# Seven more 1024 x 1024 x 1024 products turned from dense matmuls into seven block products of eight, accumulated in three PSUM banks

## The diff under test

- Products 1 to 7 are made with `Pair`: two output tiles from 28 matmuls (7 products of 4) in place of 32. `Split` makes four sums of 128x512 per pair of input tiles on VectorE; GpSimd makes four sums of weight blocks per pair.
- All pairs, those of the feed-forward too, now use three PSUM banks, X, Y and Z, of the two alternating groups. Products are accumulated on top of each other in a bank, and VectorE or ScalarE reads an intermediate state between them (`copy`, `u2`, `u3`, `c22`). The product order becomes 1, 3, 2, 4, 5, 6, 7. The same three banks serve the next pair.
- Gates (sigmoid, silu, gelu) are computed from staged half tiles. In the spatial gating, v is made in two halves of its columns, all frames for each; only the first u pair stands between v and the mixing; the product of u, mixing and gate is kept in v's layout.
- The embedding products `p @ w_ple` are all made first and staged in `D`, ahead of the gate.

```diff
 class Split:
-    def sums(self, c, dve, k, signal):
+    def first(self, c, dve, k, signal):
         ch.done(dve.tensor_tensor(self.T1[k], self.B12[k], self.B11[k], ALU.subtract))
         ch.wait()
-        ch.done(dve.tensor_tensor(self.T2[k], self.B22[k], self.T1[k], ALU.subtract))
+        ch.done(dve.tensor_tensor(self.T2[k], self.B22[k], self.T1[k], ALU.subtract), signal)
+
+    def second(self, c, dve, k, signal):
+        ch = c.dve_chain
         ch.done(dve.tensor_tensor(self.T3[k], self.B22[k], self.B12[k], ALU.subtract))
         ch.wait()
         ch.done(dve.tensor_tensor(self.T4[k], self.B21[k], self.T2[k], ALU.subtract), signal)
...
 class Pair:
-    ORDER = (("A11", "B11"), ("A12", "B21"), ("S2", "T2"), ("S3", "T3"), ("S1", "T1"), ("A22", "T4"), ("S4", "B22"))
+    PRODUCTS = {1: ("A11", "B11"), 2: ("A12", "B21"), 3: ("S2", "T2"), 4: ("S3", "T3"), 5: ("S1", "T1"), 6: ("A22", "T4"), 7: ("S4", "B22")}
+    ORDER = (1, 3, 2, 4, 5, 6, 7)
+    BANKS = {1: "X", 2: "X", 3: "Y", 4: "Y", 6: "Y", 5: "Z", 7: "Z"}
...
+    def pieces(self, pe):
+        for n in self.ORDER:
+            if n == 1:
+                start_group(c, pe, self.g)
+                block_ready(c, pe, self.b)
+            elif n == 2:
+                pe.wait_ge(c.pair_copied, self.p + 1)
+            elif n == 4:
+                pe.wait_ge(c.pair_read, 3 * self.p + 1)
+            elif n == 5:
+                start_group(c, pe, self.g + 1)
+            elif n == 6:
+                block_ready(c, pe, self.b + 1)
+                pe.wait_ge(c.pair_read, 3 * self.p + 2)
+            elif n == 7:
+                pe.wait_ge(c.pair_read, 3 * self.p + 3)
...
+    def add_all(self, dve, a, b, scale=None):
+        lo, hi = slice(0, BANK), slice(BANK, SEQ)
+        self.u2(dve)
+        self.c11_add(dve, a[:, lo], scale)
+        self.add(dve, a[:, hi], self.c.pair_u, scale)
+        self.add(dve, b[:, lo], self.c.pair_t, scale)
+        self.u3(dve)
+        self.add(dve, b[:, hi], self.c.pair_v, scale)
+        self.c22(dve, b[:, hi], b[:, hi])
+        self.c21(dve, b[:, lo], b[:, lo])
+        self.c12(dve, a[:, hi], a[:, hi])
...
 def s5_gate_phase(c, t):
+    def tensor(pe):
+        pe.wait_ge(c.s5_y_gelu, HALF)
+        for pair in units + outs:
+            pair.tensor(pe)
...
     def vector(dve):
+        for m in range(HALF):
+            gated(m)
+        dve.wait_ge(c.s5_y_done, S5_C)
+        for k in range(HALF):
+            gated(HALF + k)
+            if k == 2:
+                dve.wait_ge(c.s5_y_stored, 16 * S5_T * S5_C)
+            ys.first(c, dve, k, c.pair_ready)
+            ys.second(c, dve, k, c.pair_ready)
...
 def sgu_phase(c, t, normed):
     def tensor(pe):
-        for i in range(TT):
-            product_tc(c, pe, g_v + i, [b_v + m for m in range(KT)], h, i, normed if i == 0 else None)
-        for m in range(KT):
-            product_ct(c, pe, g_u + m, [(b_u + m, KT, P)], h)
+        for n, g in enumerate(g_v):
+            h, first = n // (TT // 2), 2 * (n % (TT // 2))
+            out = start_group(c, pe, g)
+            wide = c.ring[:, 4 * h:4 * h + 4, :].rearrange("p s (k n) -> p s k n", n=P)
+            for i in range(2):
+                for k in range(KT):
+                    last = pe.matmul(out[:, i * BANK:(i + 1) * BANK], c.B[:, k, (first + i) * P:(first + i + 1) * P],
+                                     wide[:, :, k, :], start=(k == 0), stop=(k == KT - 1))
+        us[0].tensor(pe)
...
+        for pair in us[1:] + gates + outs:
+            pair.tensor(pe)
...
     def vector(dve):
+            if n == len(g_v) - 1:
+                for k in range(HALF):
+                    hs.second(c, dve, k, c.pair_ready)
+            for i in (first, first + 1):
+                stat(i, h)
+            if not h:
+                hs.first(c, dve, n, c.pair_ready)
+                continue
...
...
 def mix_phase(c, t, aside):
     def vector(dve):
+        for k in range(HALF):
+            xs.first(c, dve, k, c.pair_ready)
+        for k in range(HALF):
+            xs.second(c, dve, k, c.pair_ready)
+        for i, pair in enumerate(pairs):
+            pair.add_all(dve, c.X[:, 2 * i + 1, :], c.X[:, 2 * i, :], ALPHA)
...
 def ff_phase(c, t, normed, aside):
     def tensor(pe):
-        for what, m, g, b in steps:
-            if what == "gate":
-                product_ct(c, pe, g, [(b, KT, P)], [c.X[:, k, :] for k in range(KT)], normed if m == 0 else None)
-            else:
-                product_ct(c, pe, g, [(b, 2, P)], [pT[:, k, :] for k in range(2)])
...
+        for m in range(KT):
+            product_ct(c, pe, g_ple + m, [(b_ple[m], 2, P)], [pT[:, k, :] for k in range(2)])
+        for pair in gates + [p[3] for p in pairs]:
             pair.tensor(pe)
```

More of the change, by code:

```diff
@@ L1041, in tensor @@
[L1041 to L1047, removed]
+    HALF = KT // 2
+    lo, hi = slice(0, BANK), slice(BANK, SEQ)
+    y, gate, sig = c.B, c.C, c.D
+    parts = lambda a, n: [a[:, (HALF * n + k) * BANK:(HALF * n + k + 1) * BANK] for k in range(HALF)]
@@ new lines, in s5_gate_phase, with gpsimd @@
+    for i in range(HALF):
+        outs.append(residual_pair(c, t["s5_w_out"][0], i, gs,
+                                  gs.needs(c, ready + 2 * HALF + 1, 3, ready + 2 * HALF + 2,
+                                       lambda k: (c.pair_ready, ready + 2 * HALF + 3 * k + 1)) if i == 0 else ()))
+    sums = Sums(c)
+    def tensor(pe):
+        pe.wait_ge(c.s5_y_gelu, HALF)
+        for pair in units + outs:
+            pair.tensor(pe)
+    def gpsimd(pool):
+        for pair in units + outs:
+            pair.pool(pool)
@@ new lines, in scalar @@
+    def scalar(act):
+        bias = c.vec["s5_b_glu"]
+        for i, pair in enumerate(units):
+            a, b = i, HALF + i
+            pair.copy(act)
+            pair.c11(act, sig[:, a, lo], ACT.Sigmoid, bias=bias[:, a:a + 1])
+            taken(c, act, pair.g)
+            act.activation(sig[:, b, :], sig[:, b, :], ACT.Sigmoid, bias=bias[:, b:b + 1]).then_inc(c.pair_staged, 1)
+            taken(c, act, pair.g + 1)
+            act.activation(sig[:, a, hi], sig[:, a, hi], ACT.Sigmoid, bias=bias[:, a:a + 1]).then_inc(c.pair_staged, 1)
+        square_pairs(c, act, outs, sums)
@@ L1049, in vector, with gated @@
     def vector(dve):
         ch = c.dve_chain
-        for m in range(KT):
+        def gated(m):
             dve.wait_ge(c.s5_y_gelu, m + 1)
             ch.done(dve.tensor_tensor(gate[:, m, :], gate[:, m, :], y[:, m, :], ALU.mult))
-        for m in range(KT):
-            taken(c, dve, g0 + m)
-            ch.wait()
-            ch.done(dve.tensor_tensor(gate[:, m, :], gate[:, m, :], sig[:, m % 2, :], ALU.mult), c.s5_gated)
-        add_to_residual(c, dve, g0 + KT, sums)
-    phase = Phase(tensor=tensor, scalar=scalar, vector=vector)
+        for m in range(HALF):
+            gated(m)
@@ new lines, in vector @@
+        dve.wait_ge(c.s5_y_done, S5_C)
[5 more added lines that the diff above has]
+            ys.second(c, dve, k, c.pair_ready)
+        for i, pair in enumerate(units):
+            a, b = i, HALF + i
+            pair.u2(dve)
+            pair.u3(dve)
+            dve.wait_ge(c.pair_c11, pair.evicted)
+            ch.wait()
+            ch.done(dve.tensor_tensor(gate[:, a, lo], gate[:, a, lo], sig[:, a, lo], ALU.mult))
+            pair.c22(dve, sig[:, b, hi])
+            pair.c21(dve, sig[:, b, lo])
+            pair.c12(dve, sig[:, a, hi])
+            dve.wait_ge(c.pair_staged, pair.staged + 1)
+            ch.wait()
+            ch.done(dve.tensor_tensor(gate[:, b, :], gate[:, b, :], sig[:, b, :], ALU.mult), c.pair_ready)
+            dve.wait_ge(c.pair_staged, pair.staged + 2)
+            ch.wait()
+            ch.done(dve.tensor_tensor(gate[:, a, hi], gate[:, a, hi], sig[:, a, hi], ALU.mult))
+            gs.first(c, dve, i, c.pair_ready)
+            gs.second(c, dve, i, c.pair_ready)
@@ L1061, in s5_gate_phase, with residual_pair, square_pairs, squares @@
+        residual_sums(c, dve, outs, sums)
+    phase = Phase(tensor=tensor, scalar=scalar, vector=vector, gpsimd=gpsimd)
     phase.sums = sums
     return phase
+def residual_pair(c, w, i, x, need=(), kt=0):
+    b, g = add_pair(c, columns(c, w, P * (2 * i + 1), 1, kt) + columns(c, w, P * 2 * i, 1, kt))
+    return Pair(c, b, g, x, need)
+def square_pairs(c, act, pairs, sums):
+    def squares(i):
+        for n in range(2):
+            taken(c, act, pairs[i].g + n)
+            sums.square(act, 2 * i + n)
+    for i, pair in enumerate(pairs):
+        pair.copy(act)
+        if i:
+            squares(i - 1)
+    squares(len(pairs) - 1)
@@ L1065, in add_to_residual, with residual_sums @@
+def residual_sums(c, dve, pairs, sums):
+    for i, pair in enumerate(pairs):
+        pair.add_all(dve, c.X[:, 2 * i + 1, :], c.X[:, 2 * i, :])
+        for m in (2 * i - 2, 2 * i - 1):
+            if m >= 1:
+                sums.collect(dve, m)
+    for m in (KT - 2, KT - 1):
+        sums.collect(dve, m)
```

(129 more changed lines are left out.)

426 lines of the change are left out of this document (220 added, 206 removed).

## The program it belongs to

```
# gated unit (S5 layer)
y = gelu(s5(branch))
y = y * sigmoid(y @ s5_w_glu + s5_b_glu)          # product 1: gated unit
x = x + (y * silu(gate)) @ s5_w_out               # product 2: output
# spatial gating (SGU layer), h = rmsnorm(x)
u, v, gate = split(h @ sgu_w_in)                  # products 3 (u) and 4 (gate); v stays dense
vn = layernorm(gelu(v))                           # over 1024 features, per frame
mixed = tril(w_s) applied to vn in blocks of 128 frames, per head, + b_s
x = x + (gelu(u) * mixed * silu(gate)) @ sgu_w_out    # product 5: output
...
# after the delta-rule and attention heads
x = ln1(ALPHA * x + heads @ w_out)                # product 6: mixing
ple = (p @ w_ple) * sigmoid(x @ w_ple_gate + b)   # product 7: embedding gate (p @ w_ple has K = 256)
x = ln2(ALPHA * x + relu(x @ w_up)**2 @ w_down + ple)   # block products already before
```

## Baseline

| | |
|---|---|
| median of 3 runs | 4298.88 us (4291.13 to 4303.82) |
| profiled execution, its span | 4300.9 us |
| PE (TensorE matmul) busy | 4016.9 us, 93%, 13135 records |
| DVE (VectorE) busy | 1615.4 us, 38% |
| ACT (ScalarE) busy | 865.3 us, 20% |
| POOL (GpSimd) busy | 428.1 us, 10% |
| DMA | 174.49 MB, mean 41 GB/s |

### Its profile

The page is one execution under the profiler, slowest core; times in us unless marked ns, Lnnn a source line. Parts: engine busy times, 40 slices in busy tenths (PEclk is TensorE's granted clock), DMA queues, the critical chain, the costliest instruction groups (busy, mean ns, idle before and its releaser), DMA issues.

```text
span 4300.9 us, 32114 instructions
## 1 busy us (share of the span) xinstructions
PE 4016.9 (93%) x13135; PEld 2024.6 (47%) x13135; DVE 1615.4 (38%) x2310; ACT 865.3 (20%) x971; POOL 428.1 (10%) x497
## 2 busy tenths in 40 slices
PE   5999999999899899977989999999989999889997
PEld 2455444454344676444434444444445554444553
DVE  6576013021333553143132433434444544324423
ACT  2113012100253121344020000000052431221122
POOL 0143000000000321022001222222100000000000
PEclk9999999999999999988999999999999999989998
DMA  4233110211011111110101111111101001003101
GB/s 117 69 73 99 36 51 8 72 31 36 18 30 44 25 31 30 56 33 10 34 20 55 39 49 39 49 39 49 39 25 26 25 15 35 20 15 96 30 11 43
DMA packets 291104, 174.49 MB, mean 41 GB/s; under 512 B 24096, under 2 KB 281999, under 8 KB 290703
## 3 DMA queue, kind: packets, MB, share of 16 engines
q1 hardware_dynamic: 253008, 126.47, 10.7%
q0 software_dynamic: 10000, 24.39, 2.1%
q10 hardware_dynamic: 27950, 21.58, 1.7%
HBM read 159.20 MB, written 13.21 MB: 40 GB/s over the span
## 4 chain that ended last, share of the span: by engine, by line
PE 53%; DVE 3%; ACT 2%; issue 1%; DMA 0%; POOL 0%; ACTq 0%; DVEq 0%
PE products L161 12%; PE products L278 9%; PE others L278 9%; PE products L2604 8%; PE products L2617 3%; PE others L2683 2%; PE products L1817 1%; PE products L179 1%; PE products L405 1%; PE products L1980 1%; PE others L2011 1%; PE products L1826 1%; PE products L3132 1%; PE products L3131 1%; PE others L1230 1%
## 5 line engine op out<-in xcount | busy, mean ns | idle before, releaser
L161 PE MATMUL products<-normed,weights 128*128 128x512 f32 x1472 | 645.8, 599 | 14.0 <-DMA weights<-in_sgu_w_in_dram 4.1
L161 PEld LDWEIGHTS products<-normed,weights 128*128 128x128 f32 x1472 | 281.5, 192 | 368.0 <-issue 352.6
L161 PE MATMUL products<-gate,weights 128*128 128x512 f32 x768 | 331.5, 592 | 2.4 <-DVE gate L1209 2.4
L2604 PE MATMUL products<-normed,weights 128*128 128x512 f32 (+2 forms) x704 | 320.7, 605 | 5.0 <-DVE normed L391 5.0
L161 PE MATMUL products<-residual,weights 128*128 128x512 f32 x672 | 295.5, 598 | 8.3 <-ACT residual L464 6.2
L161 PEld LDWEIGHTS products<-gate,weights 128*128 128x128 f32 x768 | 145.8, 190 | 186.3 <-issue 183.0
L161 PEld LDWEIGHTS products<-residual,weights 128*128 128x128 f32 x672 | 128.1, 192 | 170.8 <-issue 163.9
L2604 PEld LDWEIGHTS products<-normed,weights 128*128 128x128 f32 (+2 forms) x704 | 126.0, 186 | 163.5 <-issue 161.5
L179 PE MATMUL products<-weights,normed 128*128 128x512 f32 x384 | 167.5, 598 | 5.0 <-DVE normed L391 5.0
L278 PE MATMUL products<-gate,s_small 128*128 128x512 f32 x320 | 139.9, 592 | 0.0
L3400 POOL DMA_DIRECT2D out_dram<-work x8 | 4.3, 542 | 1214.5 <-ACT work L3389 1209.5
(11 more groups left out here) (547 smaller groups left out, 5752.1 us busy)
## 6 DMA issues: line engine op xcount, KB each, us to landing
weights<-in_w_in_dram SPq DMA_DIRECT2D x83, 512.0 KB, 3.8
weights<-in_w_up_dram SPq DMA_DIRECT2D x32, 512.0 KB, 4.2
weights<-in_w_down_dram SPq DMA_DIRECT2D x32, 512.0 KB, 5.0
weights<-in_sgu_w_in_dram SPq DMA_DIRECT2D x24, 512.0 KB, 3.9
weights<-in_s_w_in_dram SPq DMA_DIRECT2D x16, 512.0 KB, 4.1
weights<-in_w_out_dram SPq DMA_DIRECT2D x24, 256.0 KB, 2.8
work<-in_x_dram ACTq DMA_DIRECT2D x8, 512.0 KB, 10.4
branch_scratch<-work POOLq DMA_DIRECT2D x8, 512.0 KB, 2.9
```

What stands on the lines that cost most here:

```text
L161: last = pe.matmul(out[0:cols, half * BANK:(half + 1) * BANK], slot(c, b, kt, cols)[:, k, :], acts[n][:, half * BANK:(half + 1) * BANK], s ...
L2604: last = pe.matmul(out[0:cols, half * BANK:(half + 1) * BANK], slot(c, f.b, kt, cols)[:, kk, :], acts[kk][:, half * BANK:(half + 1) * BANK ...
```

## Forecast, written ahead of the run

TensorE was taken to set the end. The terms were -96 for removed records, +24 for starts, ends and restarts, -12 given back, -84 in sum, and -88 with steadier cadence: 4211 us, range 4192 to 4231.

## On the chip

The edit saved 1.4% of the run time.

| | before | changed |
|---|---|---|
| median | 4297.73 us (4291.13 to 4303.82, 4 runs) | 4238.19 us (4233.03 to 4247.22, 4 runs) |
| ratio to before | | 0.9864, interval 0.985 to 0.9878 |
| profiled execution, its span | 4300.9 us | 4234.8 us |
| PE busy, records | 4016.9 us, 13135 | 3921.8 us, 12911 |
| DVE, ACT, POOL busy | 1615.4, 865.3, 428.1 us | 1733.1, 892.4, 561.8 us |

The kernel is 59.5 us faster, where 88 us were forecast. TensorE lost the 224 records that it was to lose, and 95.1 us of busy time. So the missing time is time in which TensorE waits, or works at a lower clock.

A forecast was written before the change was run, and what follows sets the result against it.

The forecast's parts named there:

- removed records: Seven products on TensorE: 224 records fewer at 0.429 us each, 96 us, all on the path.
- all that comes back: Whole kernel: plus 24 for starts, ends and restarts, minus 12 given back, and a few us of steadier cadence.
- the embedding gate: Embedding gate: TensorE's small embedding products fill the wait for the layer norm; 6 us given back.
- the gated unit's start: Start of the gated unit: VectorE's sums between gate products stall TensorE 13 in place of 2.7 us; plus 10.
- the ends of phases and all restarts: Whole kernel: ends of phases and restarts at a lower clock cost plus 4 us.
- the steady state: Running pairs: nothing comes back; each 0.69 us VectorE read hides in at least one block product of 3.4 us.
- the strongest way to slower: All 60 pairs: reuse of three banks stalls each; at 2.5 us each 4361 us; chance of slower 0.02.
- the first u pair: Spatial gating: VectorE's sums, statistics, normalisations and read of u outlast TensorE's 10 us of first-u products; plus 8.
- wait for weights: Spatial gating: the 4.1 us wait for v's successor weights goes, since only half of v's blocks are held to the end.
- the mixing: Mixing: 2 us given back.
- The mixing start: Start of the mixing: costs plus 2 us.
- steadier cadence: Whole kernel, no place named: a few us more gain, taking the sum from -84 to -88.

The follow-up runs named there:

- run 8: Not a label: 8 is a length in us. "That run" is the changed kernel with ScalarE's small exponential behind the embedding copies; 4227.97 us, ratio 0.9822.
- both edits: Changed kernel with ScalarE's small exponential behind the embedding copies and the gated unit's sums ahead of its gate products; 4214.35 us, ratio 0.9827.

## Looking back

### Why the prediction was right in its direction and wrong in its size

The forecast was 4211 us (4192 to 4231) for a kernel that took 4297.7 to 4298.9 us; the measured time is 4238.2 us. The gain was foreseen as -96 for the removed records, +8 in sum for all that comes back, and is -96 with +37.6.

**The main cause of the outcome.** Seven 1024-cubed products need 224 fewer matmul records; at 0.429 us each that is 96 us of TensorE, which sets the time (busy for 107.57 of 110 us in a dense stretch). The records came off in full, and in the changed stretches TensorE's busy time fell by 90.9 us. Of the 96 us, 37.6 returned: 32.3 us as more waiting and 5.3 us as records at a lower clock. Two stretches account for 35.8 of the 37.6: 21.7 us from the gated unit to the next norm and 14.1 us at the embedding gate. With the program order changed at the start of both, so that the block sums and the copies that TensorE waits for go ahead of a small exponential and four gate products, the kernel took 4214.35 us, ratio 0.9827 where the change has 0.9864 and, measured again, 0.9852.

**The step that failed most: the embedding gate.** The forecast said that the small embedding products, put ahead of the gate, would fill the wait for the layer norm and give 6 us back. They filled it with two products (7.4 us) and then stopped for 23.3 us, because there are two bank pairs and ScalarE's copies that free them stood behind a 4-element exponential. That one waited for VectorE, which had 16 block sums in front, so ScalarE stood idle for 13.94 us. The stretch gave back 14.1 us instead of bringing 6: 20 us of the miss of about 28. Shown twice: with the exponential behind the copies the wait is 9.1 us and the stretch from the norm's sums to the feed-forward's end takes 905.1 us in place of 919.3; with the gate dense again it takes 918.2, so the block form had bought nothing. The exponential is 14.2 of the 20 us. The other 6 are the credit itself, which no run paid: 905.1 is 13.8 under the 918.9 of the kernel before, just the removed records (13.7). Even in the better order TensorE stops after two products, since ScalarE first ends the norm's last row (in that run 8 us after the second product) and only then copies. The wrong step was to ask what TensorE could do during the norm and not what ScalarE, which has to empty the banks, does in that time.

**The term that was mis-sized: the gated unit's start.** Forecast: a stall of 13 us in place of 2.7, since VectorE has to make the block sums between gate products, in rounds of 4.0 us, with the last sum that TensorE needs (the last T2) about 19 us after the stretch's start. The mechanism is there. TensorE waited for 4.29 + 2.84 + 3.37 + 2.26 + 1.84 = 14.6 us, within 2 of the forecast, but in part by luck: the last T2 sum ended 25.1 us after the start (438.3 us), 6 late. The rounds began 1.7 us later than foreseen, and the first two took 4.9 and 6.9 us, because four of their instructions ran slowly beside GpSimd (4.0 us more, see the last section). That late sum did not become waiting in full, because the records between the waits ran slowly: 14 of them took 10.6 us where 6.0 is their time at full clock. At full clock the same sums would have meant a stall of about 19 us (an estimate from these numbers). (The forecast also took the last of the eight gate products of the kernel before as made from about 416 us on; it was made at 422.36 us. That did not matter here, since VectorE came to it later anyway.) The records behind the last T2 sum still ran slowly and cost about 3 us more. In all, the 24 records of the first three block products took 18.0 us of work where 10.3 us is their time at full clock; before, the first 43 records took 20.3 where 18.5 is. That is 5.9 us more, where the ends of phases and all restarts of the kernel together had been given 4. The stages view of the changed kernel:

```profile
417.50:440.20 22.70, 12.37 (x16) 4.22 (x17) 20.56 (x21) 9.42 (x6) 9.96 (x10) 0.65 0.17 44
440.20:446.00 5.80, 5.80 (x10) 2.48 (x9) 0.69 (x1) 0.00 (x0) 0.00 (x0) 0.62 0.00 0
446.00:620.00 174.00, 174.00 (x406) 76.86 (x406) 63.13 (x83) 20.09 (x25) 35.69 (x28) 1.00 0.16 43
```

The granted clock is 0.65 as long as the product comes in pieces between waits, and still 0.62 when the next one runs without a gap; then it is 1.00. Between the levels of 1.2 and 2.4 GHz these stretches stand near the lower. The stretch's end, where the last pair finishes two rows at once and four adds of row sums stand between it and the norm, took 15.0 us in place of 11.4: +3.6. So the 21.7 us are 11.9 of waits at the start, 5.9 of slow records and 3.6 at the end, to within 0.3. With the sums put ahead of the gate products the stretch took 220.2 and 219.8 us in two traces, 9.7 and 10.1 less; its last T2 sum came 8.5 us earlier.

**Right.** The forecast had nothing come back in the steady state, since each read of a bank has a product of another bank to hide behind. So it is: each read between products takes 0.69 us and a block product 3.43 us, and TensorE is busy for 769.20 of 769.20 us of the feed-forward, as long as with seven banks of its own per pair (769.20 us there too, from 2331 us to the last product's end at 3100.2). The new pairs run as densely once started: 174.00 of 174.00 us from 446 to 620 us. So the strongest way to slower, a stall in each of 60 pairs from the reuse of three banks, is refuted. The Trainium skill, "PSUM — Partial Sum Buffer", The four PSUM rules, says that a synchronised read of a partial sum in the middle of an accumulation group is allowed. The pairs here are built on such reads, and the 769.20 us show that they are free where the read hides behind another bank's product.

**Right in sum, its parts less so.** The spatial gating was to return 8 us at the first u pair (the first block product, of u) and win 4.1 us from a wait for weights and 2 in the mixing. The first u pair waited 6.4 us and then ran one product in 6.39 us in place of 3.60, together 9.2. The 4.1 us wait for weights is gone, and with it slow records behind it (32 in 15.67 us in place of 14.00). The mixing with its transposes took 15.6 us in place of 20.2, a gain of 4.6 where 2 was foreseen, a wait of 2.4 us at the output product became 1.6, and the wait in front of the next norm's sums grew by 2.3. The stretch came out 1.9 us better than its records; the forecast had 2 worse. These rows leave about 2 us of the gain unplaced.

**The mixing start** was put at 2 us, and its stretch gave back 3.7: new waits of 0.3, 0.3 and 1.6 us at the front, and 3.4 us in place of 2.7 in front of the norm's sums. The slow records at its front (8 in 6.19 us) are not new; before, 16 took 9.48 us in place of 7.03.

**Credited and not seen.** A "steadier cadence" of 4 us was added to the gain; no stretch shows it.

### What to carry to other kernels

When a change makes TensorE start on something new while it waits for another engine, read the whole program order of the engine that empties PSUM: with two bank pairs TensorE was ahead of it by two products and then stopped, and a 0.2 us instruction that waits for a third engine held up everything behind it for 14 us. A scheme that trades matmuls for sums can pay at the start of each product, where the sums are all ahead of the second block product; put those sums first in VectorE's queue, before work that is only needed later. Count the waits in the order of time and price the first records after them at the clock that the trace shows there, not at full speed.

### What the runs showed of the hardware that was not expected

- VectorE's sums and GpSimd's sums slow each other down. While GpSimd made its weight sums at the gated unit's start, the same 128x512 sum on VectorE took 1.67 us in place of 0.69, and GpSimd's took up to 2.27 in place of about 1.3. Timelines of the changed kernel, VectorE and then GpSimd:

```profile
421.45 0.69 DVE L228 TENSOR_TENSOR work<-normed,work 128x512 f32<-128x512 f32 x1
...
422.77 1.67 DVE L234 TENSOR_TENSOR work<-normed,work 128x512 f32<-128x512 f32 x1
424.37 2.28 DVE L1164 TENSOR_TENSOR gate<-gate,normed 128x1024 f32<-128x1024 f32 x1
426.68 1.67 DVE L226 TENSOR_TENSOR work<-normed 128x512 f32<-128x512 f32 x1
428.38 1.67 DVE L228 TENSOR_TENSOR work<-normed,work 128x512 f32<-128x512 f32 x1
429.98 0.68 DVE L232 TENSOR_TENSOR normed<-normed 128x512 f32<-128x512 f32 x1
...
422.57 1.32 POOL L326 TENSOR_TENSOR s_small<-weights 128x512 f32<-128x512 f32 x1
...
425.53 2.27 POOL L329 TENSOR_TENSOR s_small<-weights 128x512 f32<-128x512 f32 x1
427.76 1.74 POOL L333 TENSOR_TENSOR s_small<-weights,s_small 128x512 f32<-128x512 f32 x1
```

  GpSimd ends at 429.5, and from 429.98 on VectorE is at 0.68 again. The Trainium skill, "SBUF — State Buffer", Who interferes with whom, says that a VectorE instruction with two inputs in SBUF contends with a GpSimd instruction that reads SBUF; the trace agrees. In the trace with both edits a VectorE read of PSUM at 436.46 us took 0.69 us beside a GpSimd sum that began at 436.60. The four slow VectorE instructions took 4.0 us more here than at their usual 0.69 and 1.22 us, all of it ahead of the last T2 sum. No run took the overlap away, so its share of the stall is read from the durations only.
- Unchanged code moves by more than some effects asked for here. In the stretch from 300 to 350 us, the same code, which no edit touches, had a granted clock of 1.00 in four profiles of this study and 0.86 in three, with 218 to 224 records of TensorE begun in place of 251 to 255, which is the 6 to 7 us by which the start of the gated unit differs between them (407 and 413 us). The delta rule and attention took 861.5 to 874.4 us over seven profiles. The cause of neither is settled. A gain of 10 us of 4240 is safer read from the stretch that the edit touches than from one ratio.
